# Half of the next pair's first gate product moved from before the first down parts to between the down parts

## The diff under test

For `j == 0`, chunks 2 and 3 of the next pair's first gate part no longer stand between the transposes and the rest of the hidden stage; they follow the first down part (both halves), ahead of the second down part. The matmuls, the semaphores and their counts are the same. This happens twice in the program, at pairs 0 and 4.

```diff
@@ hidden_stage
                 done.then_inc(m_hT, 1)
-                if j == 0:
-                    expert_part_product(body, 1, 0, (2, 3))
-                else:
+                if j:
                     pe.wait_ge(m_silu, it + 1)
                 if merges:
                     pe.wait_ge(m_ylo, it * 2)
@@ output_stage
                 pe.wait_ge(m_hTo, it + 1)
                 down(0, 0)
                 down(1, 0).then_inc(m_d0, 1)
+                if j == 0:
+                    expert_part_product(body, 1, 0, (2, 3))
                 down(0, 1).then_inc(m_y0, 1)
```

## The computation

```python
for e in range(N_EXPERTS):                       # 16
    h = jax.nn.silu(t @ wg[e]) * (t @ wu[e])     # wg, wu: 1024 x 512
    out = out + combine[:, e:e + 1] * (h @ wd[e])   # wd: 512 x 1024
h = layer_norm(DEEPNORM_ALPHA * h + moe, ln2_g, ln2_b)
```

## Baseline

| what | value |
|---|---|
| median of three runs | 456.25 us |
| profiled execution | 455.99 us, span 454.3 us |
| PE busy | 437.7 us (96%) |
| DVE, ACT, POOL busy | 253.1, 171.1, 63.1 us |
| main DMA queue | 137.67 MB, 77.4% of 16 engines |
| read from HBM over the span | 307 GB/s |
| chain that ended last | PE 61%, SPq 13%, DMA 12%, DVE 6%, ACT 4% |
| L1487 matmuls (gate, up) | x488, 112.2 us busy |
| L1556 matmuls (down) | x240, 57.5 us busy |

### One profiled run, no edit

The page is one execution under the profiler, slowest core; times in us unless marked ns, Lnnn a source line. Parts: engine busy times, 40 slices in busy tenths (PEclk is TensorE's granted clock), DMA queues, the critical chain, the costliest instruction groups (busy, mean ns, idle before and its releaser), DMA issues.

```text
span 454.3 us, 6943 instructions
## 1 busy us (share of the span) xinstructions
PE 437.7 (96%) x2777; PEld 301.8 (66%) x2777; DVE 253.1 (56%) x519; ACT 171.1 (38%) x272; POOL 63.1 (14%) x72
## 2 busy tenths in 40 slices
PE   7999999999999999999999999999999999999891
PEld 6889999999999999998764334443444334443240
DVE  5158979989987778997682324131321323231067
ACT  4167575446575679171772102111111011111022
POOL 8993930000000000000105400000000000000000
PEclk9999999999999999999999999999999999999996
DMA  7994543534555533999999999999999999999942
GB/s 244 295 331 152 187 155 133 180 125 152 185 186 186 187 133 141 403 407 389 422 417 368 364 426 419 423 418 422 419 423 418 425 418 424 417 423 421 419 177 92
DMA packets 40033, 139.96 MB, mean 308 GB/s; under 512 B 6784, under 2 KB 11033, under 8 KB 28736
## 3 DMA queue, kind: packets, MB, share of 16 engines
q1 hardware_dynamic: 38608, 137.67, 77.4%
q10 hardware_dynamic: 752, 1.58, 1.0%
q0 software_dynamic: 640, 0.26, 0.4%
HBM read 138.45 MB, written 1.05 MB: 307 GB/s over the span
## 4 chain that ended last, share of the span: by engine, by line
PE 61%; SPq 13%; DMA 12%; DVE 6%; ACT 4%; POOL 2%; issue 1%; DVEq 0%; ACTq 0%
PE bank L1229 18%; PE bank L1487 13%; SPq L514 10%; PE bank L1556 9%; DMA ring<-in_expert_w_down_dram 6%; PE bank L1363 5%; PE bank L1136 4%; DMA ring<-in_expert_w_gate_dram 4%; DMA ring<-in_w_in_dram 3%; SPq L529 3%; PE bank L1352 3%; POOL rounded L696 2%; PE bank L1448 2%; PE bank L1438 2%; DVE rounded L1668 1%
## 5 line engine op out<-in xcount | busy, mean ns | idle before, releaser
L1487 PE MATMUL bank<-ring,gates 128*64 128x512 f32 x488 | 112.2, 594 | 2.4 <-DMA ring<-in_expert_w_up_dram 1.3
L1229 PE MATMUL bank<-rounded 128*128 128x256 f32 x768 | 95.0, 284 | 0.0
L1229 PEld LDWEIGHTS bank<-rounded 128*128 128x128 f32 x768 | 92.8, 192 | 0.8 <-issue 0.7
L1487 PEld LDWEIGHTS bank<-ring,gates 128*64 128x64 f32 x488 | 35.4, 137 | 65.9 <-issue 61.1
L1556 PE MATMUL bank<-ring,gates 128*64 128x512 f32 x240 | 57.5, 596 | 0.1
L1712 DVE TENSOR_TENSOR rounded<-ring,rounded 128x1024 fp32r<-128x1024 f32 x32 | 37.0, 1220 | 8.3 <-ACT rounded L810 8.3
L1556 PEld LDWEIGHTS bank<-ring,gates 128*64 128x64 f32 x240 | 17.3, 137 | 34.2 <-issue 30.6
L2166 DVE TENSOR_TENSOR rounded<-bank,rounded 128x512 fp32r<-128x512 f32 x14 | 9.7, 692 | 44.0 <-ACT rounded L1033 35.4
L2139 DVE SCALAR_TENSOR_TENSOR gates<-gates,bank 128x512 f32<-128x512 f32 x8 | 6.0, 748 | 48.4 <-PE bank L1487 48.4
L810 ACT ACTIVATE rounded<-ring 128x1024 fp32r<-128x1024 f32 x32 | 31.2, 1056 | 4.5 <-PE bank L1136 4.5
L1136 PE MATMUL bank<-rounded 128*128 128x256 f32 x240 | 29.6, 284 | 0.0
(11 more groups left out here) (303 smaller groups left out, 590.5 us busy)
## 6 DMA issues: line engine op xcount, KB each, us to landing
ring<-in_expert_w_up_dram SPq DMA_DIRECT2D x32, 1024.0 KB, 17.4
ring<-in_expert_w_down_dram SPq DMA_DIRECT2D x30, 1024.0 KB, 17.9
ring<-in_expert_w_gate_dram SPq DMA_DIRECT2D x28, 1024.0 KB, 16.6
ring<-in_w_in_dram SPq DMA_DIRECT2D x10, 2048.0 KB, 7.8
ring<-in_w_branch_dram SPq DMA_DIRECT2D x2, 2048.0 KB, 7.8
ring<-in_w_out_dram SPq DMA_DIRECT2D x2, 2048.0 KB, 10.5
ring<-in_w_in_dram SPq DMA_DIRECT2D x3, 1024.0 KB, 13.4
work<-in_expert_w_gate_dram SPq DMA_DIRECT2D x2, 1024.0 KB, 17.1
```

Of the source, the lines that this page charges most:

```text
L1229: last = pe.matmul(bank[:, b, c * T:(c + 1) * T], w[wpart][:, k, at:at + P], hT_part[hpart][:, k, :], start=(k == 0 and hpart == wpart), s ...
L1487: done = pe.matmul(bank[CAP * e:CAP * e + CAP, part % 2, :], xg[:, FC * h + k, c:c + CAP], (w[k // 2][:, (2 * e + k % 2) * HALF:(2 * e + k ...
```

## On the chip

Change in run time: +0.20%.

The changed kernel takes 457.41 us (median of 20 runs, 455.29 to 458.48) against 456.16 us before (20 runs, 455.77 to 456.73). The ratio is 1.0020 with an interval of 1.0012 to 1.0028, about that of the means (457.19 and 456.21 us; the medians alone give 1.0027): it is slower, by 0.1% to 0.3%, and its times lie further apart. The profiled execution took 456.3 us, so this trace is one of the shorter executions.

What follows compares the result with a forecast made beforehand. The prediction took the weight stream to bound the kernel: an earlier first release, less the later second one, was to net about 0.4 us, giving 455.85 us against 456.16 measured before, range 455.1 to 456.5.

Steps and rivals of the forecast that it cites:

- the weight stream sets the end: Whole kernel: the chain of waits closes with a down-weight transfer landing at 437.8 us, after a stream at about 420 GB/s.
- only the last dry moment counts: A shift of the stream counts only after the queue last ran dry, placed at 256 to 260 us by the moved matmuls.
- The first release 0.9 us earlier, the second 0.9 us later: Pair 0: first down parts start near 253.0 instead of 253.90 us; TensorE's idle time puts the last release at 262.2.
- The stream resumes 1.4 us after a release: Pair 0: the transfer issued at 262.2 us was to start moving near 263.6, the same delay as before the change.
- two transfers last 5.0 us: Pair 0: two 1 MB transfers behind the first release keep the stream busy from 258.1 to 263.1 us; before, to 264.0.
- the net gain is 0.4 us: Pair 0: the next transfer starts near 263.6 us, where without the change the two transfers lasted to 264.0.
- an earlier first release is worth something: Pair 0: the first release about 0.9 us earlier lets the stream resume near 258.1 instead of 259.0 us.
- The dip of 1.6 us: Between 256 and 260 us the rate falls to 297 and 203 GB/s against 420, about 1.6 us of lost transfer.
- the move's second place, pair 4, doesn't matter: In the second body the same move finds a full queue, at 420 to 424 GB/s, and should change nothing.
- The way to a slower end: The later release opens a second hole in the stream, giving 457.4 us; slower was given a chance of 0.06.
- A hole as long as the present one: The slower case's second dry spell behind the later release, as long as the one at 256 to 260 us; 457.4 us.

## Looking back

### Why the prediction was wrong

The main cause: the moved matmuls (1.9 us) and 0.77 us in which TensorE now waits for ScalarE's copy make the last down part of pair 0, the first of the move's two places, finish later, while the first one finishes earlier. Each finished down part is a release: it lets SyncE issue the next weight transfers. The second release came 0.68 us later (261.66 instead of 260.98 us), the first 1.04 us earlier, so they lay 5.15 us apart instead of 3.43, and the kernel became 1.1 to 1.25 us slower (457.41 against 456.16 us, and 457.18 against 456.08 when it was run once more). With the same matmuls behind both down parts, which brings the second release to 260.22 us and leaves the first early, the kernel took 456.38 against 456.11 us (ratio 1.0003, 0.9994 to 1.0012): no cost is shown there.

How the late second release reaches the end was read from the traces. The weight stream, started early, runs short a second time, and the last of the 16 DMA engines comes out of that 1.3 to 1.4 us late: the transfer behind the second release landed at 269.26 and 269.14 us in the two traces of the changed kernel, at 267.87 before. The last weight transfer landed 0.31 and 1.82 us later than before in these two, and the executions took 456.30 and 457.80 us against 455.99.

**That the weight stream sets the end, and that only the last dry moment counts.** This was right. In all ten traces, of the kernel before, the changed one and the variants, the last instruction ends 16.44 to 16.47 us after the last weight transfer has landed. And delaying both releases by 0.7 us, with the order of before, made the kernel 0.8 us slower (456.94 against 456.11 us, ratio 1.0018, 1.0009 to 1.0027).

**The first release 0.9 us earlier, the second 0.9 us later.** This was right. Measured from the issue at 249.75 us (249.90 before), the first came 0.89 us earlier and the second 0.83 us later, with 0.77 us of idle time for the copy. The second release had been read 0.3 us late, though: 261.3 us is the end of a pair of issues, of which the first left at 260.98.

**The stream resumes 1.4 us after a release, and two transfers last 5.0 us, so the net gain is 0.4 us.** This step failed. The 1.4 us came from the rate, which is the sum over 16 engines, and it was taken as one number for all of them and for both releases. With the releases as they were measured, the same sum leaves a second hole of only 0.2 us (the two transfers last to 262.9, the next starts at 263.1) and gives a gain of 0.9 us. For the sum over the engines it came true in the first trace: from 300 us on, the changed kernel had 0.16 MB less to move, 0.39 us at 420 GB/s. In the second trace it had 0.11 MB more, 0.25 us.

But a transfer has landed when its last engine has, and the last engine's wait was mis-sized. In the first trace its report came 7.6 us after the issue. Its share takes 2.49 us at the pace of the full stream, so that the slowest engine lost the time up to 266.8 us, 5.1 us behind the release and 2.0 us after the last report of the transfer before; the earliest reports fit a start at 263.5. The reports of this one transfer are spread over 3.24 us, over 1.04 us before. Whether the slowest engine started late or was held up within its share, the reports don't tell; in the second trace four packets that began between 264.1 and 264.6 us took 1.8 to 2.1 us each, where 0.31 us is the median.

The Trainium skill, in "DMA: Bandwidth & Descriptors", section "Why a DMA increments its semaphore by 16 and not by 1", says that a transfer's engines finish independently and that only the full count of 16 means that all has landed; the trace agrees, with the 16 reports spread over those 3.24 us.

**What follows is made good only in part.** From there on the queue is full. The mean of the 16 reports takes 169.8 to 170.0 us to the last down transfer in all ten traces, so no time is won or lost by the engines as a whole; what varies is how far the last one lies behind that mean. In the changed kernel's first trace it was 2.66 us behind at the first transfer after the second release and 1.52 us at the last one, in its second trace 1.85 and 2.31 us, before 0.80 and 0.87 us. At the last down transfer the reports lie between 435.24 and 438.10 us in the first trace of the changed kernel, between 435.77 and 439.60 in the second, between 435.90 and 437.79 before. In the windows of the second trace of the changed kernel (456.1 us span) the stream's end looks like this:

```profile
437.00:438.00 1.00, 1.00 (x6) 0.29 (x4) 1.00 (x1) 0.20 (x1) 0.00 (x0) 1.00 0.14 57
438.00:439.00 1.00, 1.00 (x8) 0.29 (x4) 1.00 (x1) 0.00 (x0) 0.00 (x0) 1.00 0.08 33
```

and in those of the kernel before like this:

```profile
437.00:438.00 1.00, 0.92 (x6) 0.17 (x4) 0.49 (x1) 0.00 (x0) 0.00 (x0) 1.00 0.02 8
438.00:439.00 1.00, 1.00 (x6) 0.32 (x6) 0.00 (x0) 0.00 (x0) 0.00 (x0) 1.00 0.00 0
```

A share of 0.08 is little more than one engine of 16, still at work after the others. In the middle of the stream, too, TensorE waits for the last report, here at 355.12 us, with the first at 351.14 (before, 353.19 and 351.36). The same gate matmuls in the second trace of the changed kernel:

```profile
355.16 3.63 PE L1487 MATMUL bank<-ring,gates 128*64 128x512 f32 x8 [2.21 <-DMA ring<-in_expert_w_gate_dram]
```

and in the kernel before:

```profile
353.23 1.94 PE L1487 MATMUL bank<-ring,gates 128*64 128x512 f32 x8 [1.02 <-DMA ring<-in_expert_w_gate_dram]
```

These eight matmuls also took 3.63 us instead of 1.94: behind the 2.21 us of idle time the granted clock of TensorE was 0.50, the level of 1.2 GHz, from 355.2 to 358.6 us (1.00, 2.4 GHz, in the kernel before). It does not explain the longer time: the stream's mean took 170.0 us to the end as in the other traces, and the last instruction came 16.46 us after the last report.

How far behind the slowest engine is at the end differs from execution to execution (2.9 us behind the first report in one trace, 3.8 in the other). That fits the wider range of the times, but two traces don't show it.

**That an earlier first release is worth something.** No gain was seen. With half of the matmuls moved, so that the first release came 0.86 us earlier and the second as before, the kernel took 456.66 against 456.21 us (ratio 1.0003, 0.9987 to 1.0019). With the matmuls behind both down parts, both releases 0.76 us earlier and 3.43 us apart, the gain did not come either (456.38 against 456.11 us). The dip of 1.6 us that the prediction wanted to fill was read from the sum as well. In the kernel before, the transfer ahead of the dip had its first report at 257.4 and its last at 259.44 us, when the new transfers were already moving again: the leading engines had most of the gap, and for the last one there was little to win.

**That the move's second place, pair 4, doesn't matter.** No run shows a cost there: with the move at pair 4 alone the kernel took 456.50 against 456.21 us (ratio 0.9996, 0.9980 to 1.0011), with a wider spread that stays unexplained. The move at pair 0 alone took 456.96 against 456.21 us (1.0007, 0.9990 to 1.0024), so the runs with one place alone don't settle the split. The traces speak for pair 0: in the first one of the changed kernel the rate between 340 and 370 us, around pair 4, stays at 419 to 421 GB/s, and the dips are at pair 0.

**The way to a slower end.** A second hole behind the later release, 457.4 us, was named as the strongest way to lose. Its direction came true, and its chance of 0.06 was far too small; that its number is nearly the measured 457.41 us is luck. A hole as long as the present one would be 1.6 us of lost transfer; in the two traces the rate between 262 and 266 us lost 0.35 us (385 and 381 GB/s against 420) and 0.7 us (377 and 315). The loss lay with the last engines and not in the sum.

What stays open: how the cost divides between the 0.7 us by which the second release is later and the scatter of the engines that goes with the wider gap. Delaying the second release alone gave 456.86 against 456.21 us (1.0010, 0.9991 to 1.0030), which is too wide to tell. The scatter also arises without the wider gap: in the trace of the move at pair 4 alone, the longest execution of that kernel, the releases at pair 0 were 3.44 us apart, the transfer behind the second landed at 269.37 us, and the execution took 457.93 us. How often each order brings it, one or two traces a kernel can't tell, and why single engines come out of a dry spell so late was not tried.

### What to carry to other kernels

Where a stream of loads sets the end, look at each release that feeds it, and at the gap between two releases against what is in the queue between them: an earlier release that makes the next one later can lose more than it gains. Read a dip in the transfer rate engine by engine: the dip is time of the engines that are ahead, while the end belongs to the one that is behind, so filling the dip may bring nothing. Idle time that a move uncovers (here 0.77 us of TensorE) counts through the releases that it delays: where both releases still came early, the same idle time showed no cost.

### What was not expected of the hardware

After a second short dry spell the 16 DMA engines finished the same transfer over more than 3 us (reports at 266.02 to 269.26 us for one 1 MB transfer), and after 170 us of a full stream they were still 2.9 us apart. With the releases only 0.9 us further apart (4.3 instead of 3.4 us), less than the 4.98 us that the two transfers in between take, the last report already came 0.9 to 1.1 us late. In the one trace with both releases late, where the stream stopped until after 258.23 us, the engines came out together instead: the reports of the next transfers lay only 0.4 us apart (267.64 to 268.06 us). At the end of the stream they were 2.1 us apart there too.
